# Order of the output products in two mixers, and a triangular solve issued as a loop over array quarters

## The edit

It has three parts. (1) M0: attention's products are no longer made ahead of the recurrence. Those of token tile 0 stand after the last chunk of the recurrence, those of tile 1 beside the two copies of the turned outputs, and all accumulate in one bank with the recurrence's products; the partial copies (ScalarE) and their additions (VectorE) go. (2) M1's solve: each batch's first and second products are issued for two batches in turn, so that four consecutive matmuls use the four quarters of the array; batches 1 and 3 have some halves of their rows exchanged by two matmuls with a swap matrix, and two copies by VectorE; levels 1 to 4 are one loop in TensorE's program. GpSimd's masks of levels 1 and up use one buffer, and the keys that it scaled between levels come after them. (3) M1's output: the first four parts of the weight times token tile 0 are plain float32 products of the unsplit operands (16 matmuls for 48), issued as soon as chunks 0 and 1 are gated; then token tile 1's first four parts, then the other four for both tiles. All low parts are now VectorE's, none GpSimd's, and the norms of chunks 2 and 3 come before the splits of chunks 0 and 1. Bank numbers and waits follow.

```diff
@@ -517,12 +518,23 @@
         def unit_matrix(s):
             return spread(cm(C_IDC, CS), 1, [P, units(s), CS])
 
-        def products(s, bank, b, left, right):
+        def quads(s, pair, halves, banks, left, right, sem):
+
+            for u in range(8):
+                for b, home in zip(pair, halves):
+                    for par in range(2):
+                        rows, out = half(par ^ home[0]), half(par ^ home[1])
+                        last = nc.tensor.matmul(ps[out, banks[b], u * CS:(u + 1) * CS], left[rows, 8 * b + u, :], right[rows, 8 * b + u, :],
+                                                start=True, stop=True)
+                    if u == 7:
+                        last.then_inc(S[sem], 1)
+
+        def products(s, bank, b, left, right, turned=0):
 
             n = units(s)
             for u in range(n):
                 for par in range(2):
-                    last = nc.tensor.matmul(ps[half(par), bank, u * CS:(u + 1) * CS], left[half(par), n * b + u, :],
+                    last = nc.tensor.matmul(ps[half(par ^ turned), bank, u * CS:(u + 1) * CS], left[half(par), n * b + u, :],
                                             cst[half(par), C_IDC:C_IDC + CS] if right is None else right[half(par), n * b + u, :],
                                             start=True, stop=True)
...
@@ -537,16 +549,18 @@
                     if lv == 0:
 
                         pool.wait_ge(S["AT_ready"], b + 1 if s < SOLVE1 else AT0 + 2 * b + 1)
+                    elif lv == 1 and b % 2 and s >= SOLVE1:
+                        pool.wait_ge(S["AT_ready"], AT0 + 8 + b // 2 + 1)
                     elif lv >= 2:
-                        pool.wait_ge(S["T1_done"], 24 * s + 4 * (lv - 2) + b + 1)
-                        if lv == 2:
+                        pool.wait_ge(S["T1_done"], 24 * s + 4 * (lv - (2 if s < SOLVE1 else 1)) + b + 1)
+                        if lv == 2 and s < SOLVE1:
                             pool.wait_ge(S["XT_ready"], 24 * s + b + 1)
                     nc.gpsimd.tensor_tensor(batch(s, Q, b), batch(s, AT, b), level_mask(s, lv), ALU.mult).then_inc(S["QT_ready"], 1)
                 if beside:
                     beside(lv)
 
         def QT_of(s, lv):
-            return ((Q0a, Q0b) if s < SOLVE1 else (Q1a, Q1b))[lv % 2]
+            return (Q0a, Q0b)[lv % 2] if s < SOLVE1 else (Q1b if lv else Q1a)
 
         def X_of(s):
...
@@ -578,6 +592,48 @@
                     if lv < LEVELS - 1:
                         products(s, 4 + 2 * (b % 2), b, XT, T1).then_inc(S["XQX_done"], 1)
                     products(s, 5 + 2 * (b % 2), b, T1, XT).then_inc(S["XQXT_done"], 1)
+
+        def solve_pe_quads(pe, s, beside):
+
+            X, XT, T1 = X_of(s)
+            for b in range(4):
+                pe.wait_ge(S["QT_ready"], 24 * s + b + 1)
+                products(s, b, b, QT_of(s, 0), None, b % 2).then_inc(S["T1_done"], 1)
+            pe.wait_ge(S["k_out"], 4)
+            for i, b in enumerate((1, 3)):
+                mm = nc.tensor.matmul(ps[:, 6 + i, :], cm(C_SWAP), AT1[:, 8 * b:8 * b + 8, :].rearrange("p n i -> p (n i)"), start=True, stop=True)
+                mm.then_inc(S["halves_swapped"], 1)
+            beside()
+            FLIPPED, STRAIGHT = (1, 0), (0, 0)
+            pairs = ((0, 1), (2, 3))
+
+            def begin(last):
+
+                if not last:
+                    pe.sem_inc(S["half_level_begun"], 1)
+
+            def level(lv, last):
+
+                for pair in pairs:
+                    pe.wait_ge(S["QT_ready"], lv * 4 + (24 * s + pair[1] + 1))
+                    pe.wait_ge(S["X_ready"], lv * 4 + (20 * s - 4 + pair[1] + 1))
+                    pe.wait_ge(S["XT_ready"], lv * 4 + (24 * s - 4 + pair[1] + 1))
+                    begin(last)
+                    quads(s, pair, (STRAIGHT, FLIPPED), range(4), QT_of(s, 1), X, "T1_done")
+                for pair in pairs:
+                    pe.wait_ge(S["T1_ready"], lv * 4 + (20 * s - 4 + pair[1] + 1))
+                    pe.wait_ge(S["XT_ready"], lv * 4 + (24 * s - 4 + pair[1] + 1))
+
+                    pe.wait_ge(S["k_out"], 8)
+                    begin(last)
+                    if not last:
+                        quads(s, pair, (STRAIGHT, (0, 1)), range(4, 8), XT, T1, "XQX_done")
+                    for b in pair:
+                        products(s, b, b, T1, XT).then_inc(S["XQXT_done"], 1)
+
+            with pe.Fori(1, LEVELS - 1) as lv:
+                level(lv, False)
+            level(LEVELS - 1, True)
 
         def solve_act(act, s):
...
@@ -607,6 +663,34 @@
                     if beside:
                         beside(4 * (lv - 1) + b)
 
+        def solve_dve_quads(dve, v, s):
+
+            X, XT, T1 = X_of(s)
+            for b in range(4):
+                dve.wait_ge(S["QT_ready"], 24 * s + b + 1)
+                v.scalar_tensor_tensor(out=batch(s, XT, b), in0=batch(s, QT_of(s, 0), b), scalar=-1.0,
+                                       in1=unit_matrix(s), op0=ALU.mult, op1=ALU.add).then_inc(S["XT_ready"], 1)
+                dve.wait_ge(S["T1_done"], 24 * s + b + 1)
+                v.scalar_tensor_tensor(out=batch(s, X, b), in0=solve_bank(s, b), scalar=-1.0,
+                                       in1=unit_matrix(s), op0=ALU.mult, op1=ALU.add).then_inc(S["X_ready"], 1)
+                if b == 1:
+
+                    dve.wait_ge(S["QT_ready"], 24 * s + 4)
+                    for i, n in enumerate((1, 3)):
+                        dve.wait_ge(S["halves_swapped"], i + 1)
+                        v.tensor_copy(batch(s, AT1, n), solve_bank(s, 6 + i)).then_inc(S["AT_ready"], 1)
+            for lv in range(1, LEVELS):
+                for pair in ((0, 1), (2, 3)):
+                    if lv < LEVELS - 1:
+                        for b in pair:
+                            dve.wait_ge(S["XQX_done"], 16 * s + 4 * (lv - 1) + b + 1)
+                            dve.wait_ge(S["X_ready"], 20 * s + 4 * (lv - 1) + b + 1)
+                            v.tensor_tensor(batch(s, X, b), batch(s, X, b), solve_bank(s, 4 + b), ALU.subtract).then_inc(S["X_ready"], 1)
+                    for b in pair:
+                        dve.wait_ge(S["XQXT_done"], 20 * s + 4 * (lv - 1) + b + 1)
+                        dve.wait_ge(S["XT_ready"], 24 * s + 4 * (lv - 1) + b + 1)
+                        v.tensor_tensor(batch(s, XT, b), batch(s, XT, b), solve_bank(s, b), ALU.subtract).then_inc(S["XT_ready"], 1)
+
         def m0_pe(pe):
             mm = nc.tensor.matmul
...
@@ -721,16 +805,10 @@
             def project_out(h, tt, kts):
                 for kt in kts:
                     last = mm(ps[:, 2 * tt + h, :], xT[:, kt, tt * P:(tt + 1) * P], wv(base + 7 + h, CH)[:, kt, :],
-                              start=(kt == kts[0]), stop=(kt == kts[-1]))
+                              start=(kt == 0), stop=(kt == KT - 1))
                 return last
 
             pe.wait_ge(S["outsT_ready"], 2)
-            pe.wait_ge(S["scalar_step"], STEP["v_copied"])
-            for h in range(2):
-                pe.wait_ge(*w_load(base + 7 + h))
-                for tt in range(TT):
-                    project_out(h, tt, range(0, 4)).then_inc(S["attended"], 1)
-
             pe.wait_ge(S["vector_step"], STEP["beta_ready"])
             pe.wait_ge(S["decay_exp"], 8)
             for i, src in enumerate((betaT, gammaT)):
@@ -739,7 +817,7 @@
                 for c in range(NC):
                     if i:
 
-                        pe.wait_ge(S["part_out"], 4)
+                        pe.wait_ge(S["scalar_step"], STEP["v_copied"])
                     for t in range(4):
                         for par in range(2):
...
@@ -804,11 +882,15 @@
             def turn_outs(tt):
                 pe.wait_ge(S["rwkv_out"], tt + 1)
                 for c in (2 * tt, 2 * tt + 1):
-                    last = by_head((2 + tt, (c % 2) * 256), lambda t: Yr[:, 4 * c + t, :], lambda t: one)
+                    last = by_head((4 + tt, (c % 2) * 256), lambda t: Yr[:, 4 * c + t, :], lambda t: one)
                 last.then_inc(S["outs_turned"], 1)
 
+            for h in range(2):
+                pe.wait_ge(*w_load(base + 7 + h))
+                project_out(h, 0, range(0, 4))
             for tt in range(TT):
                 turn_outs(tt)
+                project_out(tt, 1, range(0, 4))
                 pe.wait_ge(S["outsT_ready"], 2 + tt + 1)
                 for h in range(2):
...
                 nc.scalar.copy(xT[:, 4:8, tt * P:(tt + 1) * P].rearrange("p t (c i) -> p c t i", c=2),
-                               ps[:, 2 + tt, :].rearrange("p (c t i) -> p c t i", c=2, t=4)).then_inc(S["outsT_ready"], 1)
+                               ps[:, 4 + tt, :].rearrange("p (c t i) -> p c t i", c=2, t=4)).then_inc(S["outsT_ready"], 1)
 
         def m0_dve(dve, v, link):
...
-            def beside_solve(n):
-
-                if n in (4, 8):
-                    tt = n // 4 - 1
-                    dve.wait_ge(S["part_out"], 4)
```

(120 more changed lines are left out.)

## The program it belongs to

```python
# M0
return jnp.concatenate([ya, yb], axis=-1) @ w_out          # ya: attention, yb: recurrence
# M1
lower = jnp.where(strict, einsum('bnhid,bnhjd->bnhij', kb, k) * decay, 0.0)   # 64 x 64 for each chunk and head
rhs = jnp.concatenate([v * beta[..., None], kb * jnp.exp(g)[..., None]], axis=-1)
sol = lax.linalg.triangular_solve(jnp.eye(C_CHUNK) + lower, rhs, left_side=True, lower=True, unit_diagonal=True)
...
o = rms_norm(o, norm_g, C_NORM_EPS) * jax.nn.silu(z)
return o.reshape(bn, s, C_V_W) @ w_out                      # 256 x 2048 @ 2048 x 1024
```

## Baseline

| stage (us from the start) | length | PE busy | VectorE busy | GpSimd busy | granted clock |
|---|---|---|---|---|---|
| M0, 107 to 139: attention's sum | 32.0 | 24.65 | 19.80 | 0.00 | 0.84 |
| M0, 139 to 194: pairs, solve | 55.0 | 53.16 | 29.78 | 35.54 | 1.00 |
| M0, 194 to 237: recurrence, output | 43.0 | 30.12 | 22.88 | 2.11 | 0.83 |
| M1, 934 to 995: solve | 61.0 | 60.93 | 29.87 | 31.61 | 1.00 |
| M1, 995 to 1024: chunks 0 and 1 | 29.0 | 27.84 | 15.39 | 4.03 | 1.00 |
| M1, 1024 to 1052: chunks 2 and 3 | 28.0 | 14.94 | 25.47 | 15.11 | 0.88 |
| M1, 1052 to 1102: output products | 50.0 | 45.79 | 16.50 | 11.29 | 0.93 |

### Its profile

How to read it: one execution, slowest core, us unless ns; L and a number is a source line. 1 busy time by engine, 2 the same in 40 slices (tenths; PEclk the granted TensorE clock), 3 DMA queues, 4 the chain that set the end, 5 groups by cost and what they waited for, 6 DMA issues and landing times.

```text
span 1637.3 us, 29994 instructions
## 1 busy us (share of the span) xinstructions
PE 1541.5 (94%) x12384; PEld 983.6 (60%) x12384; DVE 702.9 (43%) x1095; ACT 394.6 (24%) x613; POOL 122.0 (7%) x105
## 2 busy tenths in 40 slices
PE   7889889999999999996999999598999999999996
PEld 7877845544544545445999999576445445454452
DVE  3794555222322322326787545727223223223224
ACT  4352211111111111113776322422111111111111
POOL 1004300000000000002000350320000000000000
PEclk9999989999999999997999999899999999999998
DMA  9310067999999999995441002219899999999993
GB/s 341 127 50 2 11 249 281 419 416 417 417 418 417 419 418 418 418 411 186 163 154 54 2 4 113 104 57 380 339 415 419 417 417 418 418 417 419 417 418 125
DMA packets 103811, 470.92 MB, mean 288 GB/s; under 512 B 10224, under 2 KB 13440, under 8 KB 70448
## 3 DMA queue, kind: packets, MB, share of 16 engines
q1 hardware_dynamic: 101520, 463.21, 70.5%
q0 software_dynamic: 2208, 6.47, 1.3%
HBM read 468.59 MB, written 1.05 MB: 287 GB/s over the span
## 4 chain that ended last, share of the span: by engine, by line
PE 87%; DVE 8%; ACT 3%; issue 1%; DMA 0%; POOL 0%; SPq 0%; DVEq 0%; ACTq 0%
PE ps L2025 27%; PE ps L2045 14%; PE ps L342 10%; PE ps L2070 8%; PE ps L1996 7%; PE ps L525 5%; PE ps L1443 3%; PE ps L723 2%; PE ps L2037 2%; PE ps L700 1%; PE ps L2164 1%; PE ps L2008 1%; ACT w_parts L318 1%; DVE outputs_low L1770 1%; DVE w_parts L323 1%
## 5 line engine op out<-in xcount | busy, mean ns | idle before, releaser
L2025 PE MATMUL ps<-wide_ring,arena 128*64 128x512 f32 x2048 | 453.6, 595 | 0.0
L2025 PEld LDWEIGHTS ps<-wide_ring,arena 128*64 128x64 f32 x2048 | 141.4, 137 | 265.1 <-issue 261.2
L2045 PE MATMUL ps<-narrow_ring,arena 128*64 128x512 f32 x1024 | 232.2, 595 | 1.0 <-DVE arena L2383 1.0
L342 PE MATMUL ps<-xT_high,w_parts 128*128 128x256 f32 x1120 | 208.2, 287 | 8.6 <-DVE w_parts L323 3.3
L342 PEld LDWEIGHTS ps<-xT_high,w_parts 128*128 128x128 f32 x1120 | 176.5, 192 | 11.5 <-issue 4.0
L2224 ACT ACTIVATE arena<-ps 128x256 f32<-128x256 f32 x64 | 24.6, 385 | 563.7 <-PE ps L2025 563.7
L2388 DVE TENSOR_TENSOR y_parts<-ps,y_parts 128x512 fp32r<-128x512 f32 x128 | 88.2, 689 | 155.5 <-ACT y_parts L2228 155.5
L2045 PEld LDWEIGHTS ps<-narrow_ring,arena 128*64 128x64 f32 x1024 | 70.7, 137 | 133.4 <-issue 127.9
L1996 PE MATMUL ps<-one_hots,h_parts 128*128 128x256 f32 x1024 | 140.3, 285 | 0.0
L1996 PEld LDWEIGHTS ps<-one_hots,h_parts 128*128 128x128 f32 x1024 | 133.0, 191 | 5.6 <-issue 1.0
L2070 PE MATMUL ps<-y_parts,one_hots_turned 128*128 128x512 f32 x512 | 131.3, 399 | 0.0
(11 more groups left out here) (363 smaller groups left out, 1630.4 us busy)
## 6 DMA issues: line engine op xcount, KB each, us to landing
wide_ring<-in_l_exp_gate SPq DMA_DIRECT2D x128, 1024.0 KB, 9.6
wide_ring<-in_l_exp_up SPq DMA_DIRECT2D x256, 512.0 KB, 11.0
narrow_ring<-in_l_exp_down SPq DMA_DIRECT2D x128, 1024.0 KB, 16.4
wide_ring<-in_l_w_in SPq DMA_DIRECT2D x18, 1024.0 KB, 8.7
wide_ring<-in_l_w_in SPq DMA_DIRECT2D x36, 512.0 KB, 7.0
wide_ring<-in_l_w_out SPq DMA_DIRECT2D x12, 512.0 KB, 5.0
wide_ring<-in_l_w_out SPq DMA_DIRECT2D x6, 1024.0 KB, 7.3
ln_gain<-in_l_ln_g POOLq DMA_DIRECT2D x4, 512.0 KB, 6.4
```

What stands on the lines that cost most here:

```text
L342: last = nc.tensor.matmul(ps[:, u % 4, half * 256:(half + 1) * 256], lhsT, rhs, start=(n == 0), stop=(n == 3 * KT - 1))
L2025: last = mm(ps[64 * e:64 * e + 64, 4 + p, :], hTe[:, p, kt, 64 * e:64 * e + 64], gu_view((wide0 + 2 * p + e) % RING, kt), start=(kt == 0), ...
L2045: last = mm(ps[64 * e:64 * e + 64, 6 + h, :], turned[:, p, j * P + 64 * e:j * P + 64 * e + 64], narrow[:, slot, j * D + h * 512:j * D + h ...
```

## A guess before measuring

PE, over 90% busy, was taken to set the end. Front -11, M0 end +3, solve +2 and M1 output -9 sum to -15 us, or 1627; the prediction was 1626 us, range 1610 to 1636.

## On the chip

The kernel now needs 1.7% less time.

The changed kernel takes 1615.26 us, the median of four runs (1613.15 to 1616.93), against 1641.95 us of the kernel before on the same chip: a ratio of 0.9834, 95% interval 0.9819 to 0.985, 26.7 us less. The prediction was 1626 us with a range of 1610 to 1636.

The account below looks back on a forecast made before the run.

Parts of the forecast that it names:

- the other case: Second mixer's solve: if the four quarters do run side by side, some 12 us more go.
- That savings inside a mixer pass through to the end: Expert stages start when a mixer's output is done, so a mixer's saving should reach the kernel's end.
- The front of the first mixer: M0 before the pairs: moving attention's products frees 13.7 us, the pairs inherit a 2.6 us slow start; net about -11.
- The end of the first mixer: M0 output: 32 records return at 13.7 us, fill PE's waits and warm the clock; net +2 to +4 us.
- four quarters instead of two should bring nothing: M1 solve: small products go by loads or issue, about 30 ns a record; swap and loop make it +2 us.
- The exchange of halves: M1 solve: the swap adds two matmuls of 0.86 us, within the solve's +2 us.
- The way by which the forecast saw the kernel slower: M1 solve's loop stalls PE about 5 us a turn, split waits eat half M1's gain: about 1652 us; slower 0.04.
- The second mixer's output: M1 output: plain products begin at about 1043, cover the second split wait, remaining pieces end at 1096 to 1097; net -9 us.

Follow-up runs that it names:

- run 64: Not a follow-up run: the words say that PE had run 64 products with one moving column between 170 us and the pause.

## Afterwards

### Why the prediction was right on direction and in range, and wrong on the solve

The kernel got 26.7 us faster, 1615.26 us. The main cause is three savings that add up, each a shorter hold of TensorE (PE) where it sets the end. Made alone, each in the kernel before, they took off 9.5 us (the second mixer's solve, issued over four quarters of the array), 6.6 us (attention's products moved behind the recurrence) and 10.2 us (the second mixer's output), about 26 us in all. The forecast had 16 us, 1626 (its terms add to 15, 1627), since it gave the solve +2 us where it brought about 10. It named the other case in one sentence, four quarters side by side for some 12 us more, but did not put it into its sum; with it the sum would have been 1615 us. The time lies in the range because its lower end reached 16 us below the forecast, and not by the reasoning on the solve; that the two other parts came out 1.4 us worse and 1.2 us better than forecast is luck as well.

**That savings inside a mixer pass through to the end: right.** From the shared expert's first product in the first expert stage (256.37 us before, 248.60 after) to the first product of the second mixer (762.24, 754.47) both kernels take 505.87 us. Behind the second mixer the rest takes 534.2 and 535.2 us. The projection between, which the change leaves alone, was 2.8 us longer in the changed kernel's trace; it lay between 172.5 and 175.4 us among kernels with this part changed and unchanged, so it is no cost of the change.

**The front of the first mixer, 13.7 us freed and 2.6 lost to a low clock, -11: right.** The pairs, the small products behind attention's that feed the solve, start 14.8 us earlier by the span, of which 1.15 us come from the first stage, whose end varies from run to run; so 13.6. PE stood idle for 4.13 us ahead of them, and for 1.48 us ahead of attention's products before. The clock granted was 0.50, the 1.2 GHz level, in both kernels and before this stop: PE had been idle for 5.42 us ahead of the eight records that come before, and the clock was at 0.50 while they ran. So the low clock is no effect of the move, which only changed who pays for it: the pairs took 9.59 us instead of 7.13, 2.5 us. The solve behind them starts 11.2 us earlier. The Trainium skill, in "TensorE: Matmul & The Clock Gate", Part 1, describes a clock that is set by how busy the array has been; the trace agrees, with 0.50 behind the 5.42 us of idling.

**The end of the first mixer, +2 to +4 us: the output as forecast, but a term was missing.** The output takes 31.3 us instead of 27.2 (+4.1): PE now works without a break, so the moved products filled the waits of 5.9 us and of twice 0.7 us and spilled over by the rest. The recurrence takes 21.3 us instead of 18.5 (+2.8), which the forecast had no term for. PE stops for 0.73 us at 172.3, behind 64 products with one moving column, and then the clock is granted at 0.50 until about 176, so 51 small products take 2.93 us, 57 ns each instead of 29. In the kernel before, the same one-column products had no stop behind them and the clock stayed at 1.00. What PE waited for in the stop the trace does not show. Two smaller terms go the other way. The first mixer's solve gave back 1.2 us, as VectorE no longer adds partial sums in it; before, PE waited 0.84 and 0.74 us on VectorE there. The first router products behind the output took 1.95 us instead of 3.24, at a granted clock of 1.00 instead of 0.59. With the move alone in the kernel the same stop, the same output and the same fast router products come out, so all this belongs to the move. The terms of both paragraphs add to 6.8 us saved; the kernel with the move alone gained 6.6, and 8 were forecast.

**The solve, "four quarters instead of two should bring nothing", +2 us: wrong, and the largest miss.** The forecast read from three rows that small products go by weight loads or issue at about 30 ns a record whatever they stream: 64 records with one moving column took 2.01 us, 64 with 64 columns 2.09, and 32 with weights of 128 columns 2.00. The rows were read rightly and the inference was not. The first two rows are products in the same two opposite quarters of the array; those of the third fill two quarters at once, under one record. None has separate products in four quarters. So the rows show how often a quarter in use takes its next record, every 2 x 29.2 = 58 ns, and say nothing of how many quarters can do so at once. With four in turn a record takes 18 ns on average. Proof by runs: with every batch put back in two quarters, and order, loop, waits and counts kept, the kernel took 1626.72 us, a level of the solve 11.4 us instead of 8.2, and the solve 62.5 us instead of 50.1; that kernel is 16.5 us faster than the one before, which is what the other two parts bring alone (6.6 + 10.2). With the quarters kept and only the order changed, batch after batch instead of two in turn, it took 1623.04 us and a level 10.1 us. The exchange of halves cost 1.9 us, as forecast. The way by which the forecast saw the kernel slower, each turn of the loop stalling PE for about 5 us, did not come: one turn follows the other after 8.23 us with a stop of 0.2 us between them, and no run here shows such a stall.

The average of 18 ns is 1.6 times faster than 29.2 and hides the full factor of two. Inside a group of 64 records each quarter still takes a record every 58 ns, now four of them at once: 14.6 ns a record, 55 records against 27 in equal stretches of 0.58 us. The rest is three stops of 0.2 to 0.3 us a level between groups. At these rates the records of a level come to 7.5 us (256 x 14.6 and 128 x 29.2 ns), against 8.23 measured. One of the stops ends when ScalarE has copied the first two batches of T1, whose copies run from 958.48 to about 959.6, with the next group at 959.69; that it waits for them is read from these times, and what sets the other two is open.

Two sentences of the Trainium skill bear on this step. "TensorEngine Tiling (Array Packing)", under Key Properties, says that tiles operate independently and may load and multiply in parallel, and under Instruction Overhead that a matmul with one moving column has the same latency as one with 60. The second is what the rows with one and with 64 columns show, 2.01 and 2.09 us. The first is what the changed kernel shows against the one in two quarters, 14.6 against 29.2 ns.

**The second mixer's output, -9 us: right.** The forecast had the plain products, unsplit float32 ones for the first token tile, start while the splits of the others are made. Between the first product of the state and the residual addition 8.9 us went, and 10.2 us from the kernel with this part alone. On the time base of the trace before, the forecast put the start of the plain products at 1043, their end at 1062 and the end of the output products at 1097 instead of 1106; the trace, shifted by the 15.6 us that came earlier, has 1045, 1062 and 1097. The 16 plain products keep PE busy for 15.8 us while VectorE splits outputs that it needs next. They began 2 us late: PE waits 3.07 us instead of 1.36 before it turns the outputs of chunks 0 and 1, and 2.12 us more before the first plain product, whose first eight records then took 5.37 us at a low clock and 3.70 in the kernel with this part alone. One saving was not in the forecast: before, two of VectorE's splits of outputs took 2.57 and 3.14 us, where they ran beside GpSimd's splits of the weight, and 0.68 alone; in the changed kernel, where GpSimd makes none, each takes 0.7 or less. No run here has this by itself.

### What to carry to other kernels

Rows in which one resource gives the same rate for small and for tiny work show a floor of that resource as used, not of the engine: before "more quarters bring nothing" is written down, find a row that uses more quarters, or count it as open and price both ways (here -13 and 0 us for 1152 records). For chains of 64 x 64 products, putting alternate batches into the other two quarters and issuing them in turn was worth some 11 ns a record here, and would be 14.6 ns without the stops between groups (29.2 - 14.6); batch after batch gains only at the seams. An average over a stretch with stops in it hides the engine's rate, so count records inside a stretch without stops too. Work moved off a front where PE then waits is repaid less the low clock that it used to pay for; look for every other stop in the stage, as one of 0.73 us was followed by 3 us at the low clock here.

### What was not expected of the hardware

Products of different quarters start out of program order: at the seams of the solve, records of the next group start between the last ones of this group (955.28 to 955.46 us in the kernel with batches in order), and a batch takes 0.78 us instead of 0.93. In two quarters nothing mixes. (The ends of products are modelled in the profile, so only their starts can be compared.) A pause of PE of 0.73 us in the recurrence was followed by a clock granted at 0.50 from 173 to 176 us, though PE had been busy for 32.4 of the 33 us from 137 to 170. Between 170 us and the pause it had run 64 products with one moving column; which of the two counted, no run here shows.
